# Two spare products in place of eight between the rank products and the first gather

**Profile.** How to read it: one execution, slowest core, us unless ns; L and a number is a source line. 1 busy time by engine, 2 the same in 40 slices (tenths; PEclk the granted TensorE clock), 3 DMA queues, 4 the chain that set the end, 5 groups by cost and what they waited for, 6 DMA issues and landing times.

```text
span 2076.6 us, 30282 instructions
## 1 busy us (share of the span) xinstructions
PE 2029.7 (98%) x12686; PEld 1632.6 (79%) x12686; DVE 1109.8 (53%) x1460; ACT 707.5 (34%) x970; POOL 6.7 (0%) x16
## 2 busy tenths in 40 slices
PE   9999999998999999999999999999999999999998
PEld 7888888875999999999999988884445488844453
DVE  4896768425777777875677755451111254521111
ACT  4222232235534353445533355531111255411111
POOL 0000000000000000000000000000000000000000
PEclk9999999999999999999999999999999999999999
DMA  8676868550688868873588843379999732799997
GB/s 330 218 234 232 292 213 295 192 190 21 226 302 293 288 230 297 302 274 142 193 296 305 301 148 137 122 259 369 373 373 358 295 122 102 264 359 369 365 364 264
DMA packets 169726, 535.21 MB, mean 258 GB/s; under 512 B 12256, under 2 KB 81192, under 8 KB 143344
## 3 DMA queue, kind: packets, MB, share of 16 engines
q1 hardware_dynamic: 167904, 524.34, 69.6%
q0 software_dynamic: 944, 5.72, 0.7%
q10 hardware_dynamic: 736, 3.14, 0.4%
HBM read 532.08 MB, written 1.06 MB: 257 GB/s over the span
## 4 chain that ended last, share of the span: by engine, by line
PE 87%; DVE 6%; ACT 4%; DMA 2%; issue 2%; DVEq 0%; SPq 0%; ACTq 0%
PE PS L1047 17%; PE PS L1617 13%; PE PS L969 12%; PE PS L1119 7%; PE PS L1069 7%; PE PS L1636 7%; PE PS L1008 5%; PE PS L1176 5%; PE PS L1560 2%; PE PS L1584 2%; PE PS L938 1%; DVE ring_low L2435 1%; PE PS L866 1%; DMA ring<-mod_w 1%; PE PS L916 1%
## 5 line engine op out<-in xcount | busy, mean ns | idle before, releaser
L1047 PE MATMUL PS<-h_parts,FFN_HIGH 128*128 128x256 f32 x2112 | 384.5, 284 | 2.9 <-DVE h_parts L2416 2.9
L1047 PEld LDWEIGHTS PS<-h_parts,FFN_HIGH 128*128 128x128 f32 x2112 | 330.3, 193 | 3.7 <-issue 3.4
L1047 PE MATMUL PS<-h_parts,ring_low 128*128 128x256 f32 x1056 | 299.4, 284 | 0.0
L2443 DVE TENSOR_TENSOR ring_low<-ring,FFN_HIGH 128x2048 fp32r<-128x2048 f32 x99 | 226.8, 2291 | 44.6 <-ACT FFN_HIGH L1864 44.3
L2474 DVE SCALAR_TENSOR_TENSOR roots<-CB,cond_rows,roots 128x1024 f32<-128x1024 f32 x186 | 238.4, 1282 | 9.0
L1864 ACT ACTIVATE FFN_HIGH<-ring 128x2048 fp32r<-128x2048 f32 x99 | 189.0, 1909 | 106.4 <-DMA ring<-down_w 94.1
L1047 PEld LDWEIGHTS PS<-h_parts,ring_low 128*128 128x128 f32 x1056 | 203.3, 193 | 0.0
L1069 PE MATMUL PS<-GATED_HIGH,FFN_HIGH 128*128 128x256 f32 x528 | 149.4, 283 | 0.0
L1069 PE MATMUL PS<-GATED_LOW,FFN_HIGH 128*128 128x256 f32 x528 | 149.4, 283 | 0.0
L1069 PE MATMUL PS<-GATED_HIGH,ring_low 128*128 128x256 f32 x528 | 149.4, 283 | 0.0
L969 PE MATMUL PS<-h_parts,W_HIGH 128*128 128x512 f32 x352 | 138.8, 394 | 0.0
(11 more groups left out here) (383 smaller groups left out, 3883.5 us busy)
## 6 DMA issues: line engine op xcount, KB each, us to landing
CB<-mod_rows SPq DMA_DIRECT2D x192, 512.0 KB, 5.8
ring<-up_w SPq DMA_DIRECT2D x88, 1024.0 KB, 4.9
G<-moe_w SPq DMA_DIRECT2D x80, 1024.0 KB, 11.0
moe_ring<-moe_w SPq DMA_DIRECT2D x80, 1024.0 KB, 11.6
ring<-lin_w SPq DMA_DIRECT2D x55, 1024.0 KB, 4.8
ring<-down_w SPq DMA_DIRECT2D x43, 1024.0 KB, 5.9
X<-moe_w SPq DMA_DIRECT2D x32, 512.0 KB, 10.1
H<-moe_w SPq DMA_DIRECT2D x32, 512.0 KB, 10.7
```

Source lines behind the costliest of these rows:

```text
L1047: return mm(PS[:, i % 2, h * S:(h + 1) * S], a[:, k, h * P:(h + 1) * P], b[:, k, :], start=start, stop=(k == KT - 1 and j == 2), skip_grou ...
L2443: tt(ring_low[:, u % SLOTS, 0:width], ring[:, u % SLOTS, 0:width], ffn_high(f, n)[:, 0:width], ALU.subtract)\
```

**Timings so far.**

| | before |
|---|---|
| median of 3 runs | 2072.14 us (2068.87 to 2073.78) |
| profiled execution: time, span | 2078.46 us, 2076.6 us |
| mean granted TensorE clock | 0.99 of full speed |
| TensorE (PE) busy | 2029.7 us, 98% |
| TensorE weight load (PEld) busy | 1632.6 us, 79% |
| VectorE (DVE) busy | 1109.8 us, 53% |
| ScalarE (ACT) busy | 707.5 us, 34% |
| chain that ended last, TensorE's share | 87% |
| HBM traffic over the span | 257 GB/s |

**Computes.**

```python
def grouped_moe(h, router_w, router_b, w_gate, w_up, w_down):
    t = h.reshape(B_ * S, D)
    scores = jax.nn.sigmoid((t @ router_w).astype(jnp.float32))
    sel = scores + router_b.astype(jnp.float32)
    group_score = lax.top_k(sel.reshape(-1, N_GROUPS, per_group), TOP_K)[0].sum(-1)
    best_group = jnp.argmax(group_score, axis=-1)
    in_group = (jnp.arange(N_EXPERTS) // per_group)[None, :] == best_group[:, None]
    _, top_idx = lax.top_k(jnp.where(in_group, sel, -jnp.inf), TOP_K)
    top_s = jnp.take_along_axis(scores, top_idx, axis=-1)
    top_w = top_s / jnp.sum(top_s, axis=-1, keepdims=True)
    combine = jnp.einsum('nk,nke->ne', top_w, jax.nn.one_hot(top_idx, N_EXPERTS))
    for e in range(N_EXPERTS):
        he = jax.nn.silu(t @ w_gate[e]) * (t @ w_up[e])
        y = y + combine[:, e:e + 1] * (he @ w_down[e])
```

**Modification.** Behind the rank products, in both routed layers, two spare products are issued in place of eight. The six ahead of the wait for the masks stay.

```diff
                 spare_turns(6)
                 pe.wait_ge(ro_masks, l + 1)
...
                 last.then_inc(ro_ranks, 1)
-                spare_turns(8)
+                spare_turns(2)
 
                 pe.wait_ge(ht_ready, 4 * (l + 1))
                 pe.wait_ge(ht_low, 4 * l + 2)
```

**Effect.** The kernel needs nearly the same time, 0.21% more.

The kernel with two spare products takes 2075.55 us (median of 22 runs, 2070.57 to 2080.55). The kernel before, run beside it, takes 2071.76 us (22 runs, 2066.96 to 2074.95). The ratio is 1.0021, with a 95% interval of 1.0013 to 1.0029: it is slower by about 4.4 us. The ratio is not the quotient of the two medians, which lie 3.8 us apart.

A forecast was written before the change was run, and what follows sets the result against it. TensorE was taken to set the time, with 87% of the chain that ended last. Gains of 0.7 and 1.1 us in the two routed layers sum to 1.8 us off 2072; forecast 2071.2 us, range 2067.2 to 2075.2.

The forecast's parts named there:

- TensorE sets the time here, and the gather can start as soon as its list is written: Both routed layers: TensorE has 87% of the chain that ended last; the first gather needs only VectorE's selection list.
- A gain of 0.74 us in the second layer: Second routed layer: four matmul records replace sixteen, so the gather starts at about 1809.35 instead of 1810.09 us.
- In the first layer the gather's own first matmuls run in the low stretch, which gives back 1.1 us and leaves a gain of 1.1 us: First routed layer: gather starts 2.2 us earlier, but its first matmuls take 0.22 us instead of 0.11, returning about 1.1 us.
- A new low stretch lasts 3.4 us and costs 1.7 us, and is the less likely case: At the gather in both layers, turning the 1.8 us gain into about 1.6 us loss; slower by over 0.2%: chance 0.07.
- The pauses of 0.4 to 0.6 us are what may keep the clock low: New TensorE pauses of 0.4 to 0.6 us may keep the clock low in layer 0 and lower it in layer 1.

**Why the prediction was wrong.**

The main cause of the measured loss of 4.4 us (ratio 1.0021, interval 1.0013 to 1.0029) is TensorE's clock: with two spare products in place of eight, the first gather of tokens runs at 1.2 GHz more often and for longer. Five products in that place took 2072.60 us against 2074.38 us for the kernel before (ratio 0.9988), and five that last as long at the high clock but have 16 columns in place of 128 took 2078.35 us against 2072.07 us (ratio 1.0034). Those two kernels differ in nothing but the width of the spare products.

The mean granted clock of every run says the same without a trace. With none it was 0.9874 on the mean, with five narrow ones 0.9885, and with five full ones 0.9918; the kernel before, beside them, had 0.9915, 0.9922 and 0.9915. In the changed kernel it was 0.9902 on the mean, and the time followed it: the five executions with 0.988 took 2077.58 to 2080.55 us, the five with 0.992 or 0.993 took 2070.57 to 2072.84 us. An estimate for the narrow products: 0.0037 of 2074 us, at half speed, is 15 us of low clock, which costs 7.7 us; less 2 x 0.67 us for the earlier start, 6.4 us are left, and the ratio gives 7.0 us.

This is the low stretch at the first gather of each routed layer, in the traces of all eight kernels:

| spare products behind the rank products | first layer | second layer |
|---|---|---|
| eight (kernel before) | 3.4 us | none |
| two (changed kernel) | none | 6.8 us |
| five | 3.4 us | none |
| none | 10.2 us | 10.2 us |
| two, gather held back by 1.2 us | 13.7 us | 10.2 us |
| two in the first layer, eight in the second | 10.2 us | 3.4 us |
| eight in the first layer, two in the second | none | 6.8 us |
| five of 16 columns | 13.7 us | 6.8 us |

With eight or five full products the stretch was never longer than 3.4 us. With two, none or narrow ones it was 6.8 us or longer in all but one case. The traces show how. A low stretch that falls on full spare products ends after 3.4 us, as after 1810.4 us in the trace with eight of them in the second layer. One that falls on the gather itself, or on two products and then the gather, goes on until the experts' products have begun, although TensorE is never idle in it: 7.0 us of gather at 0.22 us a record, and then expert products at half rate too, with the narrow products.

Taken point by point:

- *TensorE sets the time here, and the gather can start as soon as its list is written.* Right. The pause ahead of it was 0.44 us, and the gather started 1.13 us after the spare products did, against 1.79 us with eight of them.
- *A gain of 0.74 us in the second layer.* Nearly right for a layer whose clock stays high: 6.62 us from the first rank product to the first expert product before, 5.95 us after, so 0.67 us.
- *In the first layer the gather's own first matmuls run in the low stretch, which gives back 1.1 us and leaves a gain of 1.1 us.* This is the step that failed. It left the low stretch to end where it had ended before. In the trace with two products in the first layer alone, the clock fell at nearly the same point of the layer as before and came back after 10.2 us in place of 3.4 us. From the first rank product to the first expert product that layer took 9.28 us against 8.25 us before: a loss of 1.0 us where a gain of 1.1 us was forecast, and the first 17 expert records lost another 1.0 us. The spare products were not only filler: with five or eight of them the clock came back after 3.4 us.
- *A new low stretch lasts 3.4 us and costs 1.7 us, and is the less likely case.* That such a stretch can turn the gain into a loss was right; its size and its weight were wrong. The stretches were 6.8 to 10.2 us long in three of the four layers with two products. The Trainium skill (TensorE: Matmul & The Clock Gate, section on HAM oscillation) counts the cost of low time as the time times (1 - 1.2/2.4), that is one half. The traces agree: the 6.8 us in the second layer of the changed kernel cost 1.95 us in the routing (7.90 against 5.95 us) and 1.32 us in the first expert products, 3.27 us together, against 3.4 us by that rule.
- *The pauses of 0.4 to 0.6 us are what may keep the clock low.* They are not needed for it. The narrow products left no pause, and the kernel lost 7.0 us. But a pause is not shown to be harmless: with two products and the gather held back by 1.2 us, behind a pause of 1.3 to 1.6 us, the mean granted clock was 0.9878 and the ratio 1.0042.

An estimate from the ten layers with two, five or eight full products ahead of a gather that is not held back: the low stretch is 1.7 us on the mean with eight or five (six layers) and 6.0 us with two (four layers). The difference of 4.3 us, in two layers and at one half, is 4.3 us. Less 2 x 0.67 us for the earlier start, 3.0 us slower remains. The measured interval is 2.7 to 6.0 us. Ten layers are few for such a mean, so the sizes agree only roughly. By the mean granted clock the changed kernel stands at 0.9902, and 58 runs of the kernel before, timed beside the other edits, at 0.9918. That is 6.5 us more of low clock, and an estimate of 3.2 - 1.3 = 1.9 us slower, which is below the measured interval. The clocks of the runs of the kernel before that stood beside the changed one are not on record, so part of the size stays unexplained.

The range ended at 2075.2 us and the median came to 2075.55 us. The gain and the loss had both been worked out from low stretches of 3.4 us, which made the range too narrow.

Left open is the split between the layers: two products in the first routed layer alone gave a ratio of 0.9999 (0.9984 to 1.0013), in the second alone 1.0014 (0.9999 to 1.0030). Where the low stretches lay in the executions without a profile is not known either, only how much low clock each had in all. And why the gather does not bring the clock back where full spare products do is not shown: its records too are 128 columns wide, have a weight load each and start 0.11 us apart at the high clock.

**What to carry to other kernels.**

Before spare products are cut, look at what runs behind them at the low clock. If it is useful work at which the clock stays low, as it did at this gather (up to 13.7 us), the spare products can be worth more than the time they take. Here it was enough to fill the room ahead of that work with full-width products up to the point where its input is ready: five of them took 0.9988 of the time of eight (0.9975 to 1.0001), so the three beyond that brought nothing that can be seen. Do not judge by one trace: the changed kernel's profiled execution was 3 us shorter than the one before, and its median 4 us longer. Read the mean granted clock of many executions beside it.

**What the runs showed of the hardware.**

A TensorE that is busy without a gap does not have to get the higher clock: with five products of 16 columns ahead of it, the gather started with no idle time and ran 32 records in 7.0 us (1383.26 to 1390.26) at a granted clock of 0.50, against 3.7 us (1810.09 to 1813.79) at 1.00 in the kernel before. The clock came back only at 1395.2 us, after 4.9 us of the 512-column expert products.

Ten records of 16 columns took as long from start to start as ten of 128 columns (1.13 us at the high clock in both), so nothing in the timeline's pace tells the two apart. Only the granted clock behind them does.

The low stretches do not always fall at the same instructions: the trace of the kernel before showed one at the gather of the first routed layer and none at that of the second. How much low clock there is differs between executions of one kernel too: over the 22 of the changed kernel the mean granted clock went from 0.988 to 0.993, and the time from 2080.55 to 2070.57 us. The Trainium skill (TensorE: Matmul & The Clock Gate, section What's actually happening) says that the monitor runs freely and does not restart with the kernel. That the trace with two products in the first layer had 10.2 us there, and the trace of the changed kernel none with the same instructions, agrees with it.
